# Another order of the wide and narrow matmuls in up, down and up_2

## What was changed

`product_halves` no longer issues each tile's 512-column matmul and its 256-column matmul one after the other. In up and up_2 two tiles of one row are taken together: two 512-column matmuls, then the two 256-column ones. In down the two rows of a chunk are taken together for each tile: two 512-column matmuls onto the tile's bank, then the two 256-column ones. Waits and signals stay at the chunk's head and last matmul.

```diff
+            HI, LO = 0, 1
+            TWO_TILES = [(kind, r, 2 * u + t) for r in range(2) for u in range(2) for kind in (HI, LO) for t in range(2)]
+            ROWS_TOGETHER = [(kind, r, t) for t in range(4) for kind in (HI, LO) for r in range(2)]
+
-            def product_halves(g, both, ready, at=None, peeled=2):
+            def product_halves(g, both, ready, at=None, peeled=2, sequence=TWO_TILES):
...
-                        for j in range(8):
-                            k, t = divmod(8 * c + j, 4)
-                            cs = slice(j * P, (j + 1) * P)
-                            mm(ps[:, 4 * parity + t], w_hi[:, s, cs], both[:, k].rearrange("p a t -> p (a t)"), k == 0, False)
-                            last = mm(ps[:, 4 * parity + t, TOK:2 * TOK], w_lo[:, s, cs], both[:, k, 0], False, k == g.kt - 1)
+                        for kind, row, t in sequence:
+                            k = 2 * c + row
+                            cs = slice((4 * row + t) * P, (4 * row + t + 1) * P)
+                            if kind == HI:
+                                last = mm(ps[:, 4 * parity + t], w_hi[:, s, cs], both[:, k].rearrange("p a t -> p (a t)"), k == 0, False)
+                            else:
+                                last = mm(ps[:, 4 * parity + t, TOK:2 * TOK], w_lo[:, s, cs], both[:, k, 0], False, k == g.kt - 1)
                         last.then_inc(chunk_used, 1)
...
-            product_halves(GM["up"], op, halves("up"), beside_up(GM["up"], 3), 4)
-            product_halves(GM["down"], gu, each("down"), None, 4)
+            product_halves(GM["up"], op, halves("up"), beside_up(GM["up"], 3), 4, TWO_TILES)
+            product_halves(GM["down"], gu, each("down"), None, 4, ROWS_TOGETHER)
...
-            product_halves(GM["up_2"], op, halves("up_2"), beside_up(GM["up_2"], 6), 4)
+            product_halves(GM["up_2"], op, halves("up_2"), beside_up(GM["up_2"], 6), 4, TWO_TILES)
```

## What the kernel has to compute

```python
# first block
hf = rmsnorm(x, norm_ffn_w[layer])
u = causal_dwconv(hf @ w_up[layer], conv_w[layer], conv_b[layer])   # 2048 -> 2 * 5632
a, b = jnp.split(u, 2, axis=-1)
x = x + (jax.nn.silu(a) * b) @ w_down[layer]                        # 5632 -> 2048
# second block
up = h @ w_up                                                       # 2048 -> 2 * 5632
up = causal_depthwise_conv(up, conv_w) + conv_b
gate, val = jnp.split(up, 2, axis=-1)
return (jax.nn.silu(gate) * val) @ w_down
```

## Baseline

| what | before |
|---|---|
| time, median of 3 | 2777.98 us (2777.76 to 2778.66) |
| the profiled execution | 2776.39 us, its span 2774.6 us |
| PE busy | 2698.3 us, 97% |
| PEld busy | 2481.0 us, 89% |
| DVE busy | 1803.3 us, 65% |
| ACT busy | 1322.5 us, 48% |
| DMA queue of the weights | 474.02 MB, 52.7% of 16 engines |
| chain of waits that ended last | PE 91%, DVE 6% |

### Its profile

The page is one execution under the profiler, slowest core; times in us unless marked ns, Lnnn a source line. Parts: engine busy times, 40 slices in busy tenths (PEclk is TensorE's granted clock), DMA queues, the critical chain, the costliest instruction groups (busy, mean ns, idle before and its releaser), DMA issues.

```text
span 2774.6 us, 47112 instructions
## 1 busy us (share of the span) xinstructions
PE 2698.3 (97%) x18110; PEld 2481.0 (89%) x18110; DVE 1803.3 (65%) x2093; ACT 1322.5 (48%) x1603; POOL 247.1 (9%) x181
## 2 busy tenths in 40 slices
PE   8999999999999999999999999799799999999997
PEld 8999899789999888888888899799688888889996
DVE  6676556555545777777765567996676777775444
ACT  4543364464434555555543344544355555554332
POOL 4001100001101100000001231601200000000000
PEclk9999999999999999999999999899899999999998
DMA  7545455555435555555565555355355655555552
GB/s 244 188 153 183 144 178 172 169 167 181 162 127 174 175 186 185 188 184 187 183 189 189 187 187 178 120 172 185 110 179 187 187 184 187 185 186 183 182 184 105
DMA packets 189152, 485.28 MB, mean 175 GB/s; under 512 B 15021, under 2 KB 15029, under 8 KB 188752
## 3 DMA queue, kind: packets, MB, share of 16 engines
q1 hardware_dynamic: 187216, 474.02, 52.7%
q0 software_dynamic: 1792, 9.17, 0.9%
HBM read 481.02 MB, written 2.11 MB: 174 GB/s over the span
## 4 chain that ended last, share of the span: by engine, by line
PE 91%; DVE 6%; ACT 1%; issue 1%; DMA 0%; SPq 0%; ACTq 0%; POOL 0%; DVEq 0%
PE ps L1736 91%; DVE w_lo L1075 2%; DVE op L1121 1%; DVE acc L1550 1%; ACT w_hi L661 1%; DVE hbuf L1706 1%; DVE x_res L1709 0%; DMA raw<-in_weights 0%; ACT op L696 0%; SPq L508 0%; ACT hbuf L1048 0%; ACT yres L1040 0%; ACT L686 0%; DVE mq L1093 0%; DVE rstd L1105 0%
## 5 line engine op out<-in xcount | busy, mean ns | idle before, releaser
L1736 PE MATMUL ps<-op,w_hi 128*128 128x256 f32 (+1 forms) x7232 | 1811.2, 331 | 48.6 <-DVE op L1121 29.0
L1075 DVE TENSOR_TENSOR w_lo<-raw,w_hi 128x1024 fp32r<-128x1024 f32 x900 | 1127.3, 1255 | 873.6 <-ACT w_hi L661 872.8
L661 ACT ACTIVATE w_hi<-raw 128x1024 fp32r<-128x1024 f32 x900 | 949.6, 1058 | 1181.5 <-PE ps L1736 1162.5
L1736 PE MATMUL ps<-op,w_lo 128*128 128x256 f32 x5024 | 1423.0, 283 | 0.0
L1736 PEld LDWEIGHTS ps<-op,w_hi 128*128 128x128 f32 x7232 | 1227.9, 192 | 187.8 <-issue 34.2
L1736 PEld LDWEIGHTS ps<-op,w_lo 128*128 128x128 f32 x5024 | 962.8, 192 | 0.1
L1736 PE MATMUL ps<-g,w_hi 128*128 128x256 f32 (+1 forms) x2112 | 499.9, 320 | 0.0
L1736 PE MATMUL ps<-g,w_lo 128*128 128x256 f32 x1408 | 394.4, 280 | 0.0
L1736 PEld LDWEIGHTS ps<-g,w_hi 128*128 128x128 f32 x2112 | 347.9, 188 | 31.2
L1736 PEld LDWEIGHTS ps<-g,w_lo 128*128 128x128 f32 x1408 | 266.1, 189 | 0.0
L1736 PE MATMUL ps<-w_hi,op 128*128 128x512 f32 x512 | 163.6, 394 | 0.0
(11 more groups left out here) (257 smaller groups left out, 1535.1 us busy)
## 6 DMA issues: line engine op xcount, KB each, us to landing
raw<-in_weights SPq DMA_DIRECT2D x900, 512.0 KB, 4.2
x_res<-in_x SPq DMA_DIRECT2D x8, 256.0 KB, 7.5
mem_x<-in_mem POOLq DMA_DIRECT2D x1, 2048.0 KB, 8.6
x_res<-in_x POOLq DMA_DIRECT2D x1, 2048.0 KB, 9.9
out_x<-x_res POOLq DMA_DIRECT2D x8, 256.0 KB, 2.3
rel_rev<-rel_dram POOLq DMA_DIRECT2D x1, 1024.0 KB, 6.2
hg_con<-in_hg_consts POOLq DMA_DIRECT2D x1, 576.0 KB, 7.4
par<-in_params POOLq DMA_DIRECT2D x1, 538.0 KB, 7.2
```

The lines of the kernel that those rows point to most:

```text
L661: nc.scalar.activation(w_hi[:, s], raw[:, s], ACT.Copy).then_inc(hi_rounded, 1)
L1075: TT(w_lo[:, s], raw[:, s], w_hi[:, s].bitcast(F32), ALU.subtract).then_inc(chunk_split, 1)
L1736: return nc.tensor.matmul(out, lhsT, rhs, start=start, stop=stop, skip_group_check=True)
```

## Expected

TensorE was taken to bound the kernel where the change acts. Halving the width changes was to give back 3 ns x 2,816 + 1.5 ns x 704 = 9.5 us, for 2769 us, range 2758 to 2779.

## On the chip

The kernel needs nearly the same time, 0.42% less.

The changed kernel took 2766.06 us (median of six runs, 2764.16 to 2768.32) against 2777.87 us (six runs, 2777.11 to 2778.66): a ratio of 0.9958, 95% interval 0.9948 to 0.9968, or 11.8 us less. The profiled execution took 2764.3 us, its span 2762.5 us.

A forecast was written before the change was run, and what follows sets the result against it.

The forecast's parts named there:

- TensorE bounds the three products: Up and down: TensorE always busy at full clock, other engines with room, so time moves only by a matmul's cost.
- a pair of wide and narrow costs 353 ns in up and 350 ns in down: Read from starts, against 347 ns among their own kind: alternation costs about 6 ns a pair in up, 3 in down.
- the excess sits in the wide matmul: Alternating pairs: the wide matmul before the narrow one takes 233 ns for 227; the narrow one keeps its 120 ns.
- the 227 ns of a wide matmul among its own kind: Six wide matmuls from 141.54 to 142.90 us; with a narrow one's 120 ns, 347 ns a pair without alternation.
- each change of width costs: Pairs on op and g: half as many width changes give back 3 ns x 2,816 + 1.5 ns x 704 = 9.5 us.
- all of the excess belongs to a narrow matmul following on its own bank: Rival: all of the alternation's extra cost goes in up, 2760 us; no chance of its own given.
- the excess belongs to the two halves of an operand read as one stream: Rival: extra cost stays whatever comes next, nothing gained, 2778 us; within 0.2% was given 0.32.
- The way to be slower that was named: First narrow after two wide, or two narrow in another bank, cost 4 ns more a pair, 2790 us; slower 0.07.

## Looking back

### Why the prediction was right or wrong

The forecast was 2769 us, in a range of 2758 to 2779; the time was 2766.06 us, ratio 0.9958. Direction and size came out, the reason given for them did not; that the number was near is luck.

**That TensorE bounds the three products, so that the price of a matmul goes straight to the end: right.** The sum over chunks, -14.1 us in up and up_2 and +2.35 us in down, is -11.7 us, and 11.8 us were measured. No wait came or went (PE idle ahead of the wide matmuls on op: 19.7 us before, 19.9 us after).

**That a pair of wide and narrow costs 353 ns in up and 350 ns in down: right as a reading**, and it was what made a gain possible. That the excess sits in the wide matmul, with the narrow one at its 120 ns, was read off a single pair. Over the whole rhythm the wide ones take 240, 236 and 232 ns and the narrow ones 120, 114 and 118 ns. Nor was the 227 ns of a wide matmul among its own kind a price for up: it was read where the weights stream and op is loaded, and there it rises to 233 ns when op is placed 32 bytes further, while the pairs of up get cheaper by the same move.

**The step that failed: that each change of width costs, so that half as many changes give back half of the excess,** 24 ns in up and 12 ns in down for a chunk of 16 matmuls, 9.5 us in all. Up and up_2 gave back 40 ns a chunk, and down, where the changes of width were halved as well, lost 27 ns a chunk. Four wide ones followed by four narrow ones, with half as many changes again, took 2806.7 ns a chunk, more than the 2786.7 ns of two and two. Two errors that pointed apart, 14.1 us for 8.4 in up and up_2 and a loss of 2.35 us for a gain of 1.1 in down, left the sum near the truth.

**The rivals:** that all of the excess belongs to a narrow matmul following on its own bank (2760 us) falls too. An order in which no bank follows itself stayed at 2826.7 ns a chunk in up_2, and one in which banks do follow themselves reached 2786.7 ns in up. That the excess belongs to the two halves of an operand read as one stream, whatever comes next (no gain), falls with the gain itself. The way to be slower that was named, 4 ns more a pair (given as 2790 us; over all 3,520 pairs it comes to 2792), is what down alone did: 3.3 ns more a pair.

**The main cause.** The distance from one matmul's start to the next depends on the sequence of widths together with where the streamed operand lies against the weights in SBUF. The operand of up and up_2 lay exactly 48 KiB behind w_hi. There wide-wide-narrow-narrow repeats in 348.3 ns a pair where wide-narrow takes 353.3 ns. With that operand placed 32 bytes further, and the matmuls otherwise as before, up took 2773.3 ns a chunk in either order, so the gain of the new order on it is nil there. The kernel before, moved so, took 2749.73 us, 28 us under itself and more than twice what the change brings. With the weights, and all else, moved by the same 32 bytes the old values came back (2826.7 ns a chunk in up, 2800.0 in down, both in the old order, and 2786.7 in up_2 in the new one). Down's operand has another distance, and the same sequence costs it 27 ns a chunk; with its distance 32 bytes longer it gains 22 ns instead. That it is the distance by which down differs from up is argued from this: no run gave both operands the same one. That the choice of tiles and rows plays no part is shown by three orders with one sequence of widths over different banks and rows, all at 2786.7 ns in up.

**What stays open** is how the distance does it. It would fit that the read of the next weights and that of the streamed operand get in each other's way for a few ns at certain places, but no run shows those reads, so this is argued only. Distance and order do not settle the spacing alone, either: with the operand 32 bytes further, one and the same stretch of narrow matmuls took 116.7 ns a matmul in one kernel and 117.8 ns in another that had issued the same matmuls up to there, and down_2 took 118.6 or 120.0 ns. What picks the rhythm is open. Where the operand of up and up_2 lay before the move the pairs showed no such choice: the old order took 2827 ns a chunk in all three stages that ran it there, and wide-wide-narrow-narrow 2787 ns in all seven. The Trainium skill (TensorE: Matmul & The Clock Gate, Step-by-step: what each phase is for) tells of two independent read ports, one for the streamed operand and one for the weights; by that the distance between the two should make no difference, and here it made up to 53 ns in a chunk of 16 matmuls (2826.7 against 2773.3 ns). The measurement decides. Open too is how long the pattern of distances is: six were measured, and only two of them in a second way, with the weights moved along. Nor were the weights' own slots changed.

### What to carry to other kernels

A few ns between back-to-back matmuls may be an effect of placement and not of the order in which they are issued: before reordering, move one operand by 32 or 64 bytes (here 28 us for one line, against 11.8 us for the reordering) and see whether the spacing changes where nothing else did. Look at every stage then, as the move that helped up cost 6.6 ns for each wide matmul where op is the operand that is loaded. Price each stage by the matmuls in a fixed window, by itself: one total hid a loss in down behind a gain in up. And don't take a spacing measured in one stage as the price of that form in another; it held neither across operands nor across moves of 32 bytes.

### What the runs showed of the hardware that was not expected

- Spacing against placement: narrow matmuls on op at 120.0 ns a start, and 116.7 ns with op 32 bytes further from the weights, at a granted clock of 1.00 both times.
- No pair came down to what its widths alone would give. The Trainium skill (TensorE: Matmul & The Clock Gate, Back-to-back issue gap) gives a matmul of N columns by itself a spacing of N/2.4 + 2.5 ns, which is an estimate of 216 ns for 512 columns and 109 ns for 256, 325 ns a pair, and says that with a weight load to every matmul both set the spacing. Here every matmul had its weight load, and the best pair took 345.0 ns (2760.0 ns a chunk with the operand 64 bytes further), 20 ns over that estimate.
- The same instructions at the same places can run in more than one rhythm, and keep it: with op and g 32 bytes further, down_2 ran all its 2112 matmuls on g at 120.0 ns behind an up_2 in the old order, and at 118.6 ns behind an up_2 in the two-tiles order, 2.8 us apart. With op 64 bytes further, narrow matmuls on op ran at 117.8 ns, then 130 of them at 113.3 ns, then at 117.8 ns again, with waits of PE between.
- The same move can help one form and hurt another: wide matmuls with the weights streamed and op loaded took 226.7 ns each, and 233.3 ns with op 32 or 64 bytes further, at a granted clock of 1.00.
- The rhythms of the pairs are exact: the starts repeat to the nanosecond or two through hundreds of chunks, while VectorE is busy 73% of the time in up and 50% in down (kernel before).
